# Expert feed-forward in a two-layer encoder: unsplit float32 weights in place of high and low halves

## The chip, the cores and the metric

The kernel runs on one core of a Trainium2 chip. The time is device microseconds (us) from start to end of one launch; several runs are taken and their median is used. The inputs lie in HBM in float32 and the output is float32.

## The reference, cut to what matters

A sequence of 256 tokens of width 1024 goes through two layers. Each has a mixing block (attention heads beside Fourier groups, one projection in and one out) and then a feed-forward block. Layer 0 has a dense SwiGLU, `(silu(h @ w_gate) * (h @ w_up)) @ w_down`, of inner width 3584. Layer 1 has eight experts with SwiGLUs of the same size; each token goes to its two best experts:

```python
logits = (t @ w_router).astype(jnp.float32)
top_vals, top_idx = lax.top_k(logits, TOP_K)            # TOP_K = 2 of 8
top_w = jax.nn.softmax(top_vals, axis=-1)
for e in range(N_EXPERTS):
    out = out + gates[:, e:e + 1] * swiglu(t, e_gate[e], e_up[e], e_down[e])
```

256 tokens times two choices are 512 places over eight experts. Every expert's weights (3 x 1024 x 3584 floats, 44 MB) have to be read once; an expert with more than 128 places is run twice and read twice.

## The kernel before

**Granules and jobs.** All weights pass as granules of 1 MiB, [128 partitions x 2048 floats], that is, four blocks of 128 x 512. Layer 0 has 9 + 42 granules, layer 1 has 9 and then one *job* of 42 granules per expert, or two for an expert with over 128 tokens (`moe_base` = 60 is the first granule of job 0). A job has seven inner chunks of 512: two granules of gate, two of up, two of down for each. It takes up to 128 tokens. A flag in `jobtab`, read by every engine at the start of a job (L274), says whether it has more than 64 (`wide == 1`).

**Split weights.** TensorE multiplies here in the fast format float32r. To keep float32's accuracy a granule is split: ScalarE copies it, rounded, to `whi` (`split_hi`, L960), VectorE subtracts that from the original and writes `wlo` (`split_lo`, which goes through `tt`, L1261). Three buffers of each go round (`SPL`). The tokens are split too. A wide job (`swiglu` with `f is mo`) forms each product in three matmuls, high x high, high x low, low x high (`mm3`, all through `mm`, L496). A narrow job (`packed`) puts the high and the low part of 64 tokens side by side in the 128 columns of the array and needs two matmuls, one with `whi` and one with `wlo`; `fold_T` adds the two halves and transposes. One granule of the six of a chunk, the first of down, is not split in a narrow job: `down_full` multiplies plain float32 `actf` with plain float32 `raw[:, 1]`. Its stationary operand has 64 columns and its outputs go alternately to rows 0-63 and 64-127 of a PSUM bank, that is, to the two halves of the array's columns.

**Buffers and loads.** SyncE issues every weight DMA, in the order of the granules (L319 inside `load`). Granules 0 to 5 of a job go to five *near* slots (`NSLOT`; slot 0 serves granules 0 and 5), granules 6 to 41 to a ring of six (`RAW`). A slot is written again when VectorE has split what was in it (`lo_ready`) and, for ring slot 1, when `down_full` has used it (`w_used`). Granules 0 and 1 of a job are split ahead, at the end of the job before (`AHEAD`, `before_last`).

**Around the granules.** At the start of a job TensorE does two gate granules, then `scatter`: four float32 matmuls of 512 columns that bring the last job's outputs back to token order; VectorE adds them to `xs` (`add_x`). Near the end of a job `gather` collects the tokens of the next one, two halves of eight float32 matmuls of 128 columns, with the transpose of the last chunk between them; then come the two last down granules. ScalarE and VectorE copy and split the gathered tokens (`x_hi`, `x_lo`). In each chunk a wide job also has four transposes (`act_T`, L690), a narrow one two `fold_T` of four small float32 matmuls each.

The functions that the change touches, and those that call them:

Of the kernel before, what the change touches and what calls it, by code (L numbers as in the profile page):

```python
# [27 lines left out]
P = 128  # L28
# [19 lines left out]
AHEAD = 2  # L48
# [33 lines left out]
def build_trunk(nc, x, positions, norm_mix, w_in, q_norm, k_norm, sink, w_fmix, g_attn_out,  # L82
                g_fourier_out, w_out, norm_ffn, ffn_gate, ffn_up, ffn_down, w_router,
                e_gate, e_up, e_down, consts, out):
    with ExitStack() as ctx:
# [63 lines left out]
        xT = hT[:].rearrange("p v k s -> p (v k s)")[:, 0:2 * KD * P].rearrange("p (k s v) -> p k s v", k=KD, v=2)  # L149
        xP = hT[:].rearrange("p v k s -> p (v k s)")[:, 0:2 * KD * P].rearrange("p (k c) -> p k c", k=KD)  # L150
        actP = actT[:].rearrange("p v t b s -> p (v t b s)")[:, 0:4 * P].rearrange("p (b v s) -> p b v s", b=4, v=2)
        actPk = actT[:].rearrange("p v t b s -> p (v t b s)")[:, 0:4 * P].rearrange("p (b c) -> p b c", b=4)
# [107 lines left out]
        sel_s, gth_s, xhi_s, xlo_s = sem("sel_ready"), sem("gathered"), sem("job_x_hi"), sem("job_x_lo")  # L260
# [43 lines left out]
        def _(sp):  # L304
# [7 lines left out]
            def used_raw(g):  # L312

                sp.wait_ge(w_used, g - RAW + 1)
# [66 lines left out]
            def job_start(n, w):  # L381
                wg, wu, wd = w
                base = n * JOBG + moe_base
                for i, s in enumerate([up_gran(w_, j, h) for w_, j in ((wg, 0), (wu, 0), (wg, 1)) for h in range(2)]):
                    if isinstance(n, int):
                        if i == 0:
                            sp.wait_ge(h_s, 20)
                        if i == 4:
                            sp.wait_ge(h_s, 24)
                    elif i < NSLOT:  # L390
                        sp.wait_ge(lo_ready, base - JOBG + (i if i else NSLOT) + 1)
                    if i == NSLOT:
                        sp.wait_ge(lo_ready, base + 1)
                    load(near_raw[i % NSLOT], s, near_landed[i % NSLOT])
                for i, s in enumerate(lap_srcs(w, 1) + [up_gran(wg, 2, 0), up_gran(wg, 2, 1)]):
                    sp.wait_ge(lo_ready, base - RAW + i + 1)
                    if i == 1 and not isinstance(n, int):
                        sp.wait_ge(w_used, base - RAW + 2)
                    put(i, s)

            def job_rest(n, w):
                wg, wu, wd = w
                base = n * JOBG + moe_base
                with sp.Fori(0, LAPS - 2) as j:
                    for i, s in enumerate(lap_srcs(w, j + 2) + [up_gran(wg, j + 3, 0), up_gran(wg, j + 3, 1)]):
                        slot_free(base + 2 * RAW + j * 6 + i)
                        if i == 1:
                            used_raw(base + 2 * RAW + j * 6 + 1)
                        put(i, s)
                for i, s in enumerate(lap_srcs(w, LAPS) + [down_gran(wd, JF - 1, 0), down_gran(wd, JF - 1, 1)]):  # L410
                    slot_free(base + LAPS * RAW + i)
                    if i == 1:
                        used_raw(base + LAPS * RAW + 1)
# [11 lines left out]

            for i in range(AHEAD):
                sp.wait_ge(lo_ready, (njobs - 1) * JOBG + moe_base + i + 1)
                sp.sem_inc(near_landed[i], 16)
# [65 lines left out]
        def _(pe):  # L494
# [269 lines left out]
            def packed(base, lap, n7, after_gate0, before_last, y_free, tokens):  # L764

                def proj(g, i, half, to_bank, first=False):

                    pe.wait_ge(lo_ready, g + 1)
                    for b in range(4):
                        k = 4 * half + b  # L770
                        whb, wlb = block_of((moe_base + i) % SPL, b)
# [23 lines left out]
                def down_full(j, first):  # L795

                    pe.wait_ge(landed[1], (lap + j + 2) * 16)
                    pe.wait_ge(mo.lo, (n7 + j) * 2 + 1)
                    for c in range(2):
                        for b in range(2):  # L800
                            m = mm(bank[4 + c][b * HALFP:(b + 1) * HALFP, :], actf[:, b, :],
                                   raw[:, 1, (2 * b + c) * 512:(2 * b + c + 1) * 512], first, False)
                    m.then_inc(w_used, 1)

                def down_split(j, g, i, half, last):

                    pe.wait_ge(lo_ready, g + 1)
                    pe.wait_ge(mo.lo, (n7 + j) * 2 + 2)
                    for kk in range(2):
                        for c in range(2):  # L810
                            whb, wlb = block_of((moe_base + i) % SPL, 2 * kk + c)
                            a = actPk[:, 2 * half + kk, :]
                            mm(bank[4 + c][:], a, whb, False, False)
                            m = mm(bank[4 + c][:], a, wlb, False, last and half == 1 and kk == 1)
                    m.then_inc(w_used, 1)

                proj(base, 0, 0, 0, True)
                proj(base + 1, 1, 1, 0, True)
                after_gate0()
                proj(base + 2, 2, 0, 2)  # L820
                gate_T(0)
                proj(base + 3, 3, 1, 2)

                def body(j, first):
                    g = base + 4 + j * 6
                    proj(g, 4, 0, 0)
                    up_T(j)
                    proj(g + 1, 5, 1, 0)
                    proj(g + 2, 6, 0, 2)
                    if first:  # L830
                        y_free()
                    down_full(j, first)
                    down_split(j, g + 4, 8, 1, False)
                    gate_T(j + 1)
                    proj(g + 5, 9, 1, 2)
                body(0, True)
                with pe.Fori(1, JF - 1) as j:
                    body(j, False)
# [3 lines left out]
                for half in range(2):  # L842
                    down_split(JF - 1, base + JOBG - 2 + half, JOBG - 2 + half, half, True)
# [69 lines left out]
            with pe.Fori(0, njobs) as n:  # L913
# [16 lines left out]
                def job_split(k, t=0):  # L930
                    if k % 4 == 0:
                        pe.wait_ge(xlo_s, n * 2 + k // 4 + 1)

                with pe.If(wide == 1):
                    swiglu(mo, 1, lambda k, t: xT[:, k, :, 0], lambda k, t: xT[:, k, :, 1],
                           n * JOBG + moe_base, moe_base, n * JF, after_gate0=scatter_last,
                           before_last=gather_next, y_free=y_free, tokens=job_split)
                with pe.Else():
                    packed(n * JOBG + moe_base, n * LAPS + moe_base // RAW - 1, n * JF,
# [7 lines left out]
        def _(act):  # L947
# [56 lines left out]
            def mix(l):  # L1004
# [81 lines left out]
                his(b + 8, b + 9)  # L1086
# [7 lines left out]
            def swiglu(f, tiles, base, off0, granule, n7, start=None, before_last=None, done=0):  # L1094
# [12 lines left out]
                if start:  # L1107
                    start()
# [14 lines left out]
                if before_last:  # L1123
                    sp_(JOBG - 12, 2)
                    before_last(0)
                actT_hi(f, tiles, n7 + JF - 1)
                if before_last:
                    before_last(1)
                    sp_(JOBG - 11, 2)
# [19 lines left out]
            his(moe_base + 1)  # L1149
            def x_hi(n, half):  # L1150
                act.wait_ge(gth_s, n * 2 + half + 1)
                nc.scalar.activation(xT[:, 4 * half:4 * half + 4, :, 0],
                                     bank[half][:].rearrange("p (k s) -> p k s", k=4), ACT.Copy).then_inc(xhi_s, 1)

# [4 lines left out]
            def packed(base, granule, n7, start, before_last):  # L1159

                def sp_(i, extra=0, count=1, granules=None):
# [605 lines left out]
```

## Time and profile before

| | us |
|---|---|
| median of 3 runs | 1550.78 (1550.15 to 1551.8) |
| the profiled execution | 1551.35 |
| its span, first to last instruction | 1549.5 |
| TensorE matmuls busy | 1440.1 (93%) |
| VectorE busy | 1135.8 (73%) |
| ScalarE busy | 965.0 (62%) |

Layer 0, the second mixing block and the router fill the first 470 us of the span, the jobs the rest. TensorE's name in the rows is PE (PEld for its loads of the stationary operand), VectorE's DVE, ScalarE's ACT, SyncE's SP (SPq where it issues). `x8` is a count of merged records; a float32 matmul leaves two records, a float32r one. A piece in square brackets is the idle time ahead and what ended it.

### The profile page before, as it was taken

What the parts mean: (1) busy time and instruction counts of PE and PEld (TensorE: products, weight loads), DVE (VectorE), ACT (ScalarE), POOL (GpSimd) and SP (SyncE); (2) the same over time, 40 slices, a digit from 0 to 9 for tenths busy, and PEclk for the clock granted to TensorE, in tenths of its full rate; (3) what the DMA queues carried; (4) which work ended last, traced back from release to release, by engine and by line L of the source; (5) the groups of instructions that cost most, each with busy time, mean ns of one, the idle gap of its engine ahead of it and who ended that gap; (6) DMA issues with size and microseconds to landing.
All of it is one profiled execution on the core that took longest, in us unless ns stands there. A gap on an engine that the chain in (4) does not pass through costs nothing.

```text
span 1549.5 us, 20101 instructions
## 1 busy us (share of the span) xinstructions
PE 1440.1 (93%) x6756; PEld 1121.3 (72%) x6757; DVE 1135.8 (73%) x925; ACT 965.0 (62%) x888; POOL 11.4 (1%) x24
## 2 busy tenths in 40 slices
PE   7989999999878989999999999899899999998997
PEld 5778888877776666677887887666666888666665
DVE  4665445444857878878887987877887987887877
ACT  4654333344636767766775776676676676767775
POOL 0010000000000000000000000000000000000000
PEclk9999999999979999999999999999999999999999
DMA  9275555551063999998998899899999899899995
GB/s 336 101 125 203 195 184 185 186 187 70 5 262 137 396 400 361 397 400 326 370 374 311 327 356 393 316 396 393 381 397 392 318 371 376 317 400 389 386 397 219
DMA packets 180561, 466.26 MB, mean 301 GB/s; under 512 B 7447, under 2 KB 9623, under 8 KB 162488
## 3 DMA queue, kind: packets, MB, share of 16 engines
q1 hardware_dynamic: 179408, 462.66, 79.7%
q0 software_dynamic: 1120, 3.25, 1.5%
q8 instruction: 16, 0.26, 0.1%
q14 instruction: 9, 0.07, 0.0%
q10 hardware_dynamic: 8, 0.00, 0.0%
HBM read 464.84 MB, written 1.05 MB: 301 GB/s over the span
## 4 chain that ended last, share of the span: by engine, by line
PE 61%; DVE 13%; DMA 9%; issue 8%; ACT 7%; SPq 0%; DVEq 0%; ACTq 0%
PE bank L496 60%; DVE wlo L1261 9%; DMA raw<-in_e_down_dram 8%; ACT whi L960 6%; DVE xs L1261 1%; PE bank L690 1%; DVE hT L1261 1%; DVE actT L1261 1%; PE bank L519 1%; SPq L319 0%; DVE probs L1261 0%; DVE probs L1593 0%; ACT hT L998 0%; PE bank L638 0%; ACT probs L1059 0%
## 5 line engine op out<-in xcount | busy, mean ns | idle before, releaser
L1261 DVE TENSOR_TENSOR wlo<-raw,whi 128x2048 fp32r<-128x2048 f32 (+1 forms) x349 | 791.9, 2283 | 233.4 <-ACT whi L960 231.1
L960 ACT ACTIVATE whi<-raw 128x2048 fp32r<-128x2048 f32 x347 | 661.4, 1913 | 282.9 <-PE bank L496 223.8
L496 PE MATMUL bank<-whi,hT 128*128 128x512 f32 (+1 forms) x2112 | 736.3, 399 | 40.9 <-DVE wlo L1261 32.4
L496 PE MATMUL bank<-wlo,hT 128*128 128x512 f32 (+1 forms) x1392 | 543.3, 390 | 0.0
L496 PEld LDWEIGHTS bank<-whi,hT 128*128 128x128 f32 x2112 | 400.2, 191 | 148.9 <-DVE wlo L1261 47.6
L496 PEld LDWEIGHTS bank<-wlo,hT 128*128 128x128 f32 x1392 | 264.9, 190 | 50.6 <-issue 2.1
L496 PE MATMUL bank<-whi,actT 128*128 128x512 f32 x752 | 257.9, 397 | 40.2 <-DVE actT L1261 40.0
L496 PEld LDWEIGHTS bank<-whi,actT 128*128 128x128 f32 x752 | 141.1, 188 | 103.3 <-DVE wlo L1261 69.6
L496 PE MATMUL bank<-wlo,actT 128*128 128x512 f32 x472 | 185.3, 393 | 0.0
L496 PEld LDWEIGHTS bank<-cst,zs 128*128 128x128 f32 x704 | 97.6, 195 | 13.7 <-issue 7.7
L496 PE MATMUL bank<-cst,zs 128*128 128x64 f32 (+1 forms) x704 | 101.6, 288 | 0.0
L496 PEld LDWEIGHTS bank<-wlo,actT 128*128 128x128 f32 x472 | 88.7, 188 | 17.6
L496 PE MATMUL bank<-raw,zs 128*64 128x512 f32 x288 | 69.7, 605 | 0.0
L1261 DVE TENSOR_TENSOR wlo<-side,whi 128x2048 fp32r<-128x2048 f32 x18 | 41.2, 2286 | 23.5 <-ACT whi L960 23.5
L1091 ACT ACTIVATE actT<-bank 128x512 fp32r<-128x512 f32 x35 | 20.3, 598 | 58.1 <-PE bank L690 58.1
L1104 ACT ACTIVATE probs<-bank 128x512 f32<-128x512 f32 x35 | 20.2, 598 | 42.7 <-PE bank L496 42.7
L1261 DVE TENSOR_TENSOR wlo<-probsT,whi 128x2048 fp32r<-128x2048 f32 x19 | 43.3, 2280 | 2.7 <-ACT whi L960 2.7
L496 PE MATMUL bank<-probs 128*128 128x512 f32 (+2 forms) x86 | 40.3, 610 | 4.6 <-DMA probs<-in_norm_mix_dram 3.2
L496 PE MATMUL bank<-probs,hs 128*128 128x128 f32 x320 | 41.2, 285 | 3.3 <-DVE probs L1586 3.3
L960 ACT ACTIVATE whi<-probsT 128x2048 fp32r<-128x2048 f32 x19 | 36.3, 1909 | 11.6 <-PE bank L496 11.6
L496 PEld LDWEIGHTS bank<-probs,hs 128*128 128x128 f32 x320 | 39.9, 201 | 4.1 <-DVE probs L1586 3.4
L496 PEld LDWEIGHTS bank<-raw,zs 128*64 128x64 f32 x288 | 17.5, 136 | 33.4 <-issue 33.4
(154 smaller groups left out, 768.6 us busy)
## 6 DMA issues: line engine op xcount, KB each, us to landing
raw<-in_e_down_dram SPq DMA_DIRECT2D x126, 1024.0 KB, 7.7
raw<-in_e_up_dram SPq DMA_DIRECT2D x108, 1024.0 KB, 8.6
raw<-in_e_gate_dram SPq DMA_DIRECT2D x90, 1024.0 KB, 8.8
probsT<-in_e_gate_dram SPq DMA_DIRECT2D x18, 1024.0 KB, 6.3
raw<-in_ffn_gate_dram SPq DMA_DIRECT2D x14, 1024.0 KB, 5.1
raw<-in_ffn_up_dram SPq DMA_DIRECT2D x14, 1024.0 KB, 5.0
raw<-in_ffn_down_dram SPq DMA_DIRECT2D x14, 1024.0 KB, 4.8
raw<-in_w_in_dram SPq DMA_DIRECT2D x9, 1024.0 KB, 5.2
```

Of the source, the lines that this page charges most:

```text
L496: return nc.tensor.matmul(o, a, b, start=start, stop=stop)
L519: m = nc.tensor.transpose(bank[i][:, k * P:(k + 1) * P], hs[:, t, at_:at_ + P], ident)
L690: m = nc.tensor.transpose(bank[4 - tiles + t][:, b * P:(b + 1) * P], down_rows(actg[:, t, :], b), ident)
L960: nc.scalar.activation(whi[:, off % SPL, :], src, ACT.Copy).then_inc(hi_ready, count)
L1091: nc.scalar.activation(actThi[:, t].rearrange("p b s -> p (b s)"), bank[4 - tiles + t][:], ACT.Copy).then_inc(f.hi, 2 // tiles)
L1104: nc.scalar.activation(actg[:, t, :], bank[t][:], ACT.Silu).then_inc(f.silu, 2 // tiles)
L1261: return nc.vector.tensor_tensor(o, a, b, op)
```

## The change

In layer 1's jobs no weight and no token is split any more. Both kinds of job multiply plain float32 with plain float32, straight out of the buffers in which the DMA landed. The dense layer and the mixing blocks keep the split.

- A narrow job uses the form of `down_full` for all its granules: 64 stationary columns (`xF` or `actf`), outputs alternately in rows 0-63 and 64-127.
- A wide job has a new function `large` with 128 stationary columns (`xW`, `actW`).
- ScalarE only copies the gathered tokens (`x_copy`, now at the start of the job that uses them), the outputs, and what lies between the products. VectorE only multiplies, adds and selects.
- TensorE waits for the DMA (`landed_granule`), not for VectorE. SyncE writes a slot again when TensorE has used what was in it (`used`), for all slots. That holds for near slot 0 too: granule 5 of a job is issued once granule 0 of the same job has been used.
- Granules 60 and 61 are not split in the mixing block and after the router, and what counted them (`AHEAD`) is gone.
- `fold` pairs rows p and p + 64 where it paired 2p and 2p + 1.

```diff
-            def used_raw(g):
-                sp.wait_ge(w_used, g - RAW + 1)
+            def used(g):
+                sp.wait_ge(w_used, g + 1)
...
                     elif i < NSLOT:
-                        sp.wait_ge(lo_ready, base - JOBG + (i if i else NSLOT) + 1)
+                        used(base - JOBG + (i if i else NSLOT))
                     if i == NSLOT:
-                        sp.wait_ge(lo_ready, base + 1)
+                        used(base)
                     load(near_raw[i % NSLOT], s, near_landed[i % NSLOT])
                 for i, s in enumerate(lap_srcs(w, 1) + [up_gran(wg, 2, 0), up_gran(wg, 2, 1)]):
-                    sp.wait_ge(lo_ready, base - RAW + i + 1)
-                    if i == 1 and not isinstance(n, int):
-                        sp.wait_ge(w_used, base - RAW + 2)
+                    used(base - RAW + i)
                     put(i, s)
...
# TensorE, narrow jobs
-                        mm(bank[to_bank][:], xP[:, k, 0:P], whb, half == 0 and b == 0, False)
-                        m = mm(bank[to_bank][:], xP[:, k, 0:P], wlb, False, half == 1 and b == 3)
+                        rows_ = slice((b % 2) * HALFP, (b % 2 + 1) * HALFP)
+                        m = mm(bank[to_bank][rows_, :], xF[:, k, :], w[:, b * 512:(b + 1) * 512],
+                               half == 0 and b < 2, half == 1 and b >= 2)
...
# TensorE, wide jobs (new function large)
+                    for b in range(4):
+                        k = 4 * half + b
+                        if first:
+                            tokens(k)
+                        m = mm(bank[to_bank][:], xW[:, k, :], w[:, b * 512:(b + 1) * 512],
+                               half == 0 and b == 0, half == 1 and b == 3)
+                    m.then_inc(w_used, 1)
...
# ScalarE, start of a job
+            def x_copy(n, to, width):
+                for half in range(2):
+                    act.wait_ge(gth_s, n * 2 + half + 1)
+                    copy(to[:, 4 * half:4 * half + 4, :],
+                         bank[half][:].rearrange("p (k s) -> p k s", k=4)[:, :, 0:width], x_in_s)
```

The order of the work on TensorE inside a chunk stays as it was in both kinds of job: gate half, transpose or fold, gate half, up half, two down granules, (fold), up half.

## Rows read from the trace of the kernel before

**Rows 1.** The page: GB/s that the DMA moved in 40 slices of the span.

```profile
GB/s 336 101 125 203 195 184 185 186 187 70 5 262 137 396 400 361 397 400 326 370 374 311 327 356 393 316 396 393 381 397 392 318 371 376 317 400 389 386 397 219
```

**Rows 2.** Windows, by job: from:to, length, engines' busy time (xcount), clock, DMA share, GB/s.

```profile
467.40:582.80 115.40, 102.76 (x486) 74.19 (x486) 87.10 (x64) 79.23 (x71) 0.00 (x0) 0.98 0.82 311
582.80:695.50 112.70, 102.18 (x490) 73.97 (x489) 90.89 (x65) 79.77 (x69) 0.00 (x0) 1.00 1.01 386
695.50:822.20 126.70, 124.81 (x553) 101.69 (x551) 110.96 (x72) 90.45 (x61) 0.00 (x0) 1.00 0.96 359
822.20:951.90 129.70, 127.88 (x572) 104.96 (x572) 109.42 (x72) 89.51 (x62) 0.00 (x0) 1.00 0.90 340
...
1180.50:1307.20 126.70, 124.80 (x553) 101.67 (x551) 110.99 (x72) 90.47 (x62) 0.00 (x0) 1.00 0.95 359
...
1422.70:1535.60 112.90, 102.09 (x490) 74.01 (x490) 90.88 (x65) 79.95 (x69) 0.00 (x0) 1.00 0.96 368
```

**Rows 3.** The page: the chain that ended last, by line; VectorE's splits. Waits in total.

```profile
PE bank L496 60%; DVE wlo L1261 9%; DMA raw<-in_e_down_dram 8%; ACT whi L960 6%; DVE xs L1261 1%; PE bank L690 1%; DVE hT L1261 1%; DVE actT L1261 1%; PE bank L519 1%; SPq L319 0%; DVE probs L1261 0%; DVE probs L1593 0%; ACT hT L998 0%; PE bank L638 0%; ACT probs L1059 0%
L1261 DVE TENSOR_TENSOR wlo<-raw,whi 128x2048 fp32r<-128x2048 f32 (+1 forms) x349 | 791.9, 2283 | 233.4 <-ACT whi L960 231.1
...
PEld bank L496 <- DVE wlo L1261: 117.2, 102, 3.3
```

**Rows 4.** ScalarE's timeline in a wide job: silu of two successive chunks (start, length).

```profile
740.76 0.60 ACT L1104 ACTIVATE probs<-bank 128x512 f32<-128x512 f32 x1 [0.39 <-PE bank L496]
...
757.91 0.60 ACT L1104 ACTIVATE probs<-bank 128x512 f32<-128x512 f32 x1 [0.39 <-PE bank L496]
```

**Rows 5.** TensorE's timeline in a wide job: scatter, transposes, the matmul behind each.

```profile
707.54 3.60 PE L496 MATMUL bank<-probs 128*128 128x512 f32 x8
710.57 0.79 PE L496 MATMUL bank<-whi,hT 128*128 128x512 f32 x1
...
719.97 0.74 PE L690 MATMUL bank<-cst,probs 128*128 128x128 f32 x4 [0.45 <-DVE probs L1261]
720.47 0.48 PE L496 MATMUL bank<-whi,hT 128*128 128x512 f32 x1
```

**Rows 6.** Timeline of TensorE and its loads: one `down_full` of a narrow job.

```profile
609.20 1.94 PE L496 MATMUL bank<-raw,zs 128*64 128x512 f32 x8
...
609.68 0.14 PEld L496 LDWEIGHTS bank<-raw,zs 128*64 128x64 f32 x2 [0.29 <-issue]
610.11 0.14 PEld L496 LDWEIGHTS bank<-raw,zs 128*64 128x64 f32 x2 [0.29 <-issue]
```

**Rows 7.** TensorE's timeline at a narrow job's end: fold, second gather, first down granule.

```profile
580.76 1.05 PE L496 MATMUL bank<-cst,zs 128*128 128x64 f32 x8
581.65 2.00 PE L496 MATMUL bank<-probs,hs 128*128 128x128 f32 x16
583.46 0.47 PE L496 MATMUL bank<-whi,actT 128*128 128x512 f32 x1
```

**Rows 8.** Windows with the DMA queues full, columns as in rows 2.

```profile
680.00:690.00 10.00, 8.07 (x39) 5.14 (x38) 7.16 (x6) 6.42 (x5) 0.00 (x0) 1.00 1.02 408
620.00:690.00 70.00, 62.96 (x301) 45.03 (x301) 55.86 (x40) 49.66 (x41) 0.00 (x0) 1.00 1.04 400
450.00:470.00 20.00, 14.22 (x70) 13.48 (x70) 11.73 (x60) 5.01 (x6) 0.00 (x0) 0.55 1.04 398
```

**Rows 9.** DMA issues at 493 us, onto empty queues: KB, us from issue to landing.

```profile
raw<-in_e_up_dram SPq DMA_DIRECT2D x1, 1024.0 KB, 4.9
```

**Rows 10.** Job 0's start: load of granule 4; TensorE's first granule; clock.

```profile
448.11 0.37 SPq L319 DMA_DIRECT2D side<-in_e_gate_dram  x1
...
473.57 0.49 PE L496 MATMUL bank<-whi,hT 128*128 128x512 f32 x1 [2.38 <-DVE wlo L1261]
...
475.00:480.00 5.00, 5.00 (x15) 3.66 (x14) 2.29 (x1) 2.17 (x3) 0.00 (x0) 0.69 0.00 0
```

**Rows 11.** TensorE's timeline at the end: the last matmul of the last job.

```profile
1540.16 0.39 PE L496 MATMUL bank<-wlo,actT 128*128 128x512 f32 x1
```

More of the change, by code:

```diff
@@ L47 @@
 GW = 2048
-AHEAD = 2
 RAW, SPL = 6, 3
@@ L793, in up_T, with down_half @@
                     fold_T(ucopy, 256)
-                def down_full(j, first):
-                    pe.wait_ge(landed[1], (lap + j + 2) * 16)
-                    pe.wait_ge(mo.lo, (n7 + j) * 2 + 1)
+                def down_half(j, i, half, extra=0, first=False, last=False):
+                    w = landed_granule(i, extra)
+                    pe.wait_ge(mo.lo, (n7 + j) * 2 + 2)
                     for c in range(2):
-                        for b in range(2):
-                            m = mm(bank[4 + c][b * HALFP:(b + 1) * HALFP, :], actf[:, b, :],
-                                   raw[:, 1, (2 * b + c) * 512:(2 * b + c + 1) * 512], first, False)
-                    m.then_inc(w_used, 1)
@@ L805, in down_split @@
[L805 to L815, printed above, removed]
@@ L817, in packed @@
-                proj(base, 0, 0, 0, True)
-                proj(base + 1, 1, 1, 0, True)
+                        for kk in range(2):
+                            rows_ = slice(kk * HALFP, (kk + 1) * HALFP)
+                            m = mm(bank[4 + c][rows_, :], actf[:, 2 * half + kk, :],
+                                   w[:, (2 * kk + c) * 512:(2 * kk + c + 1) * 512],
+                                   first and half == 0, last and half == 1)
+                    m.then_inc(w_used, 1)
+                proj(0, 0, 0, first=True)
@@ L839, in packed @@
+                with pe.Fori(0, JF - 2) as lap:
+                    body(lap + 1, 10, lap)
                 before_last(0)
@@ L1157, in y_copy, with large, silu, act_in @@
                     copy(ysb[:, c * 512:(c + 1) * 512], bank[4 + c][:], yc_s)
-            def packed(base, granule, n7, start, before_last):
-                def sp_(i, extra=0, count=1, granules=None):
-                    split_hi(base + i + extra * 6, moe_base + i, granule(i, extra), count, granules)
+            def x_copy(n, to, width):
+                for half in range(2):
+                    act.wait_ge(gth_s, n * 2 + half + 1)
+                    copy(to[:, 4 * half:4 * half + 4, :],
+                         bank[half][:].rearrange("p (k s) -> p k s", k=4)[:, :, 0:width], x_in_s)
+            def large(base, n7, start):
+                def silu(granules):
+                    act.wait_ge(w_used, granules)
+                    nc.scalar.activation(actg[:, 0, :], bank[0][:], ACT.Silu).then_inc(mo.silu, 2)
+                def act_in(j):
+                    act.wait_ge(mo.T, (n7 + j) * 2 + 2)
+                    nc.scalar.activation(actW.rearrange("p b s -> p (b s)"), bank[3][:], ACT.Copy).then_inc(mo.lo, 2)
+                start()
+                silu(base + 2)
+                with act.Fori(0, JF - 1) as j:
+                    act_in(j)
+                    silu(base + j * 6 + 6)
+                act_in(JF - 1)
+            def packed(base, n7, start):
                 def gate_copy(j, granules):
@@ L1664, in _ @@
             router()
-            for half in range(2):
-                x_lo(0, half)
-            los(moe_base + 1)
             dve.wait_ge(rowc_s, 2)
```

264 lines of the change are left out of this document (100 added, 164 removed).

## The prediction, made before the change was run

> **What bounds the kernel now.** I read the GB/s line first. Up to slice 12 the DMA moves 100 to 200 GB/s, and from slice 13 on mostly 360 to 400 [rows 1]. The change touches only that second stretch, so I cut it into its jobs, which the starts of ScalarE's copies of the gathered tokens mark. There are nine, 42 granules each, in the order narrow, narrow, wide, wide, narrow, narrow, wide, narrow, narrow: only the third, fourth and seventh have 553 to 572 matmul records and take 126.7, 129.7 and 126.7 us; a narrow one takes 112.7 to 115.7 [rows 2]. I write N and W for them; a pair N,N takes 228.1 us (467.4 to 695.5).
>
> Each kind has its own limit. In W TensorE is busy 124.8 of 126.7 us, and the DMA moves 359 GB/s [rows 2]. One chunk of W follows the other after 757.91 - 740.76 = 17.15 us [rows 4], seven of them are 120.1 us, and scatter and gather make the rest. So W is bound by TensorE. In N TensorE is busy 102 of 112.7 us, with waits for VectorE's low halves (117.2 us over the whole span [rows 3]), and the DMA already moves 386 GB/s [rows 2], where it reached 398 to 400 with full queues and 408 in its best 10 us [rows 8]. So N is near the DMA's limit before the change: 42 MiB at 400 GB/s are 42 x 2.62 = 110.1 us of 112.7. The chain of waits has 60% TensorE, 15% splits and 8% DMA, which is this mixture [rows 3].
>
> **What the change does to a wide job.** It takes every split off ScalarE (1.9 us each) and VectorE (2.29 us each [rows 3]); neither is on W's path, so that brings nothing there. TensorE's work per block changes from three float32r matmuls to one float32 matmul. A float32 matmul of 512 columns stands in the trace: scatter is four of them, each with another load of its stationary operand, eight records. It starts at 707.54; the matmul behind it is recorded at 710.57 with 0.79 us where its like behind others takes 0.39 to 0.40, so it really began some 0.40 later, at 710.97 [rows 5]. That is 3.43/4 = 0.857 us for each; I take 3.41 for a granule of four, the small rest being scatter's end. Four transposes take 720.47 - 719.97 = 0.50 us [rows 5]. A chunk becomes 6 x 3.41 + 0.50 = 20.96 us in place of 17.15. A job becomes 7 x 20.96 = 146.7, plus scatter 3.4, two gathers of 583.46 - 581.65 = 1.81 [rows 7], and 0.4 for waits as at 719.97: **154.1 us**, 27 more than 126.7. Behind the transposes ScalarE copies 512 columns (0.6 us, as the silu of rows 4), which two up and gate granules of 3.41 cover. The DMA needs 2.62 us for what takes TensorE 3.41, so it is not late. From below a granule could cost no less than 8 x 0.42 = 3.39; from above I allow 0.1 us for a load laid bare at each granule (a first matmul behind a wait takes 0.48 to 0.50, not 0.39 [rows 5]), 4 us a job.
>
> **What it does to a narrow job.** Every granule now has the form of `down_full`, whose eight records take 1.94 us from first start to last end, in four pairs 0.43 apart [rows 6]: the two column halves do run side by side. Back to back that is 1.72 to 1.77; I take 1.74. TensorE's work is 42 x 1.74 = 73.1, 14 folds of 581.65 - 580.76 = 0.89 with a little for the change of tile (0.95) = 13.3, scatter 3.4 and gathers 3.6, together 93.4 us. That is under the 110.1 us of the DMA, so the DMA sets N's length, and what counts is when it stands still.
>
> SyncE issues in order. The near slots 0 to 4 are free early, so those granules of the next job are issued right behind granule 41 of this one; then SyncE waits for granule 0 of the new job to be *used*, with the ring's refill queued behind that wait. Behind a W or at the start all five have landed by then and the DMA stands idle. Inside a pair it still has some of the five in its queue, and nothing is lost. Pair: granule 0 used after 1.74 + 0.15; granule 5 lands 4.9 us later, as a lone issue did [rows 9]; granules 6 to 81 at 2.62 each are 199.1. There granule 81 (39 of the second job) has landed. Behind it TensorE has its 1.74, gather, fold, gather (1.81 + 0.95 + 1.81) and two down granules, 9.8 us. The sum is 1.9 + 4.9 + 199.1 + 9.8 = **215.7 us**, 12.4 less than 228.1. I checked that the ring of six suffices: granule 12 waits for granule 6, which is used about 19 us into a job, while the DMA has work on granules 5 to 11 until about 1.9 + 2.3 + 18.3 = 22.5 us. The two folds, the ScalarE copies and VectorE's product lie a granule or more ahead of their use; the copies of the tokens, now at the job's start on ScalarE, lie beside the last two down granules (3.5 us in N, 6.8 in W).
>
> The Trainium skill ("DMA: Bandwidth & Descriptors", "Where 436 GB/s comes from") states that a load can approach the 435 GB/s of the 16 SBUF ports. By that, an estimate from the page, a granule takes 2.41 us and the three pairs lose another 3 x 76 x 0.21 = 48 us. The trace does not reach that rate: 398 GB/s with VectorE and ScalarE little busy, 400 with both at work [rows 8], so taking their reads away should not raise it. I keep 2.62 and make the faster transfer a rival.
>
> **Start and end.** Before, TensorE began granule 0 at 473.57 [rows 10], released by VectorE's split. Now it waits for ScalarE's `x_copy`, behind two row copies and a table load that end near 473.5: I take 474.7. Bounds: 473.6 with nothing in the way; 478 if the clock, 0.69 in the stretch behind [rows 10], makes the first two granules twice as long. Only granules 0 to 4 are loaded by then (the last issued at 448.11 [rows 10]), as behind a W, so the first pair has the same sum. The split of granule 60 that VectorE loses ahead of the router is covered by TensorE's matmuls. The end is unchanged: from the last matmul's end (1540.16 + 0.39 [rows 11]) to the span's end, 1549.5 - 1540.5 = 9.0 us.
>
> **Sum.** 474.7 + 3 x 215.7 + 3 x 154.1 + 9.0 = 474.7 + 647.1 + 462.3 + 9.0 = 1593.1 us of span. The profiled execution has 1551.35 - 1549.5 = 1.85 around its span, hence 1594.9, against its own 1551.35: +43.6. It lies 0.57 above the median, so the median comes to **1594**. In short: three pairs give back 37 us, three wide jobs cost 80.
>
> **Rivals.**
> 1. *The transfer gets faster (the other side).* Place: the pairs, in the 76 granules between restart and last gather. Price: 228 us of total for each us per granule. The forecast turns to "no change" where a granule takes 2.62 - 43.6/228 = 2.43 us, which is 432 GB/s, and down to TensorE's own 93.4 us a job (pair 186.8) the total would be 1594 - 3 x 28.9 = 1507. For it: ScalarE and VectorE drop over half of their SBUF traffic. Against it: the 398 of rows 8 with little of that traffic, and a best 10 us of 408. The page cited above speaks for it. Chance 0.06, somewhere in 1507 to 1565.
> 2. *The wide jobs pay more.* If each of a W's 168 matmuls lays its load bare by 0.1 us, as one behind a wait does [rows 5], a job takes 17 us more: 1594 + 3 x 17 = 1645. Against it: eight records of scatter show no such gap. Chance 0.07 for 1613 to 1650.
> 3. *The clock falls in narrow jobs.* TensorE now waits for transfers there: 93.4 of 108 us busy, where it was 102 of 112.7. At half clock N takes 187 us: 474.7 + 6 x 187 + 462.3 + 9 + 1.9 = 2070. In rows 10 the clock was 0.69 behind the idle time of the router. Against it: 1.00 in all N jobs but the first, with waits of the same kind [rows 2]. Chance 0.03.
> 4. *The two halves do not overlap in the gate and up granules*, so that the change doesn't do what it says. Then a granule takes 3.41 and N 93.4 + 42 x 1.67 = 163.5: 1929. Against it: `down_full` has the same shapes, alternation and shared bank [rows 6]. Chance 0.02.
>
> **How the numbers follow.** The forecast has 0.82, with a range of its own from 1583 (2.57 us a granule as at 408 GB/s: -11) to 1612 (the 390 GB/s or so of whole jobs, 2.69 us: +16). Taking in the lower part of rival 2 and a start 3 us off either way, the range for 8 times in 10 is 1576 to 1620. A measurement of this kernel can tell 0.2% (3 us) from no change. Faster by more: 0.05, the larger part of rival 1. Within 0.2%: 0.01. Slower: 0.94, forecast, rivals 2 to 4 and the rest of rival 1.
>
> **What would show it.** Right: a chunk of W 21.0 us apart in ScalarE's silus and W jobs of 154; pairs N,N of 216 with 400 GB/s in all but their first 5 us; TensorE's waits there put down to DMA; pairs of records 0.43 us apart; ScalarE and VectorE far below half busy in the jobs. Wrong: a W chunk under 18 us, a granule under 2.5 us in transfer, or a clock under 1.00 in N. A GB/s line that dips inside a pair would say that the ring of six is too short for a slot held until use.

## The result

The changed kernel takes 1607.28 us (median of 4 runs, 1603.58 to 1610.52); the kernel before, beside it on the same chip, 1551.29 (4 runs, 1550.15 to 1556.67). The ratio is 1.0353, with a 95% interval of 1.0316 to 1.039. The forecast was 1594 with a range of 1576 to 1620: slower, as forecast, but 13 us more than forecast. The profiled execution took 1609.88 us with a span of 1608.0.

The page of the changed kernel has rows that answer to [rows 1] and [rows 3], here with the busy line of the engines ahead. Work on the chain that ended last is given as shares of the span.

```profile
PE 1515.9 (94%) x6252; PEld 824.8 (51%) x6253; DVE 336.5 (21%) x498; ACT 320.5 (20%) x500; POOL 11.5 (1%) x24
GB/s 344 84 137 215 183 186 181 184 142 53 96 37 381 397 399 397 400 396 266 297 319 222 302 296 311 327 400 395 400 396 400 287 296 310 297 398 400 396 400 273
PE 73%; DMA 22%; ACT 1%; DVE 1%; SPq 1%; issue 1%; ACTq 0%; DVEq 0%
L1265 DVE TENSOR_TENSOR wlo<-raw,whi 128x2048 fp32r<-128x2048 f32 (+1 forms) x61 | 137.2, 2255 | 101.8 <-ACT whi L996 101.4
```

VectorE fell from 1135.8 us busy to 336.5, ScalarE from 965.0 to 320.5. VectorE makes 61 low halves where it made 349 [rows 3], and its splits, 9% of the chain before, are 0% of it now. The DMA rose from 8% of it to 22%. So the kernel now has only two limits in its jobs, and the GB/s line shows them as two levels: 395 to 400 where the DMA is the limit, 266 to 327 where TensorE is, with one slice of 222.

The windows show the same two levels job by job, as in [rows 2]. They are cut where TensorE starts the first granule of each: pair, wide, wide, pair, wide, pair (from:to, length, busy time and records of each engine, granted clock, DMA share, GB/s).

```profile
479.04:699.36 220.32, 202.91 (x976) 81.61 (x976) 16.52 (x40) 26.25 (x51) 0.00 (x0) 0.99 1.02 389
699.36:853.96 154.60, 154.60 (x407) 72.36 (x406) 10.12 (x20) 10.54 (x18) 0.00 (x0) 1.00 0.84 300
853.96:1008.54 154.58, 154.58 (x406) 72.06 (x404) 10.12 (x20) 10.14 (x18) 0.00 (x0) 1.00 0.81 285
1008.54:1226.33 217.79, 201.01 (x978) 81.03 (x977) 16.51 (x40) 26.23 (x50) 0.00 (x0) 1.00 1.02 392
1226.33:1381.01 154.68, 154.68 (x407) 72.17 (x405) 10.12 (x20) 10.15 (x18) 0.00 (x0) 1.00 0.85 303
1381.01:1599.10 218.09, 200.88 (x977) 81.03 (x976) 16.52 (x40) 25.04 (x48) 0.00 (x0) 1.00 0.99 380
```

In a wide job TensorE has no idle time at all (154.60 of 154.60) and the DMA has room. In a pair TensorE is busy 201 of 218 us, and the DMA is full.

The windows of [rows 2] are cut elsewhere, at ScalarE's copies, so these can't be subtracted from those job by job. The kernel before has the first granules of its first two wide jobs, and of the pair behind them, here:

```profile
701.84 0.50 PE L496 MATMUL bank<-whi,hT 128*128 128x512 f32 x1 [1.37 <-DVE wlo L1261]
831.59 0.39 PE L496 MATMUL bank<-whi,hT 128*128 128x512 f32 x1
961.24 0.39 PE L496 MATMUL bank<-whi,hT 128*128 128x512 f32 x1
```

Cut in this way its wide jobs take 129.7 us each, all three alike, and its pairs 228.3 (from 473.57), 225.6 and 224.0. A wide job now costs 24.9 us more, three of them 74.7; the pairs save 8.0, 7.8 and 5.9 us, together 21.6. The net of the jobs is 53 us, where the forecast had 43.

Two windows inside pairs, with the DMA queues full, answer to [rows 8]:

```profile
1030.00:1100.00 70.00, 63.54 (x308) 24.29 (x304) 3.42 (x11) 7.89 (x15) 0.00 (x0) 1.00 1.04 399
1120.00:1190.00 70.00, 64.06 (x305) 24.69 (x303) 6.98 (x17) 7.29 (x14) 0.00 (x0) 1.00 1.04 397
```

And TensorE's timeline there shows what it waits for (start, length, idle time ahead in brackets):

```profile
1189.98 1.94 PE L485 MATMUL bank<-raw,zs 128*64 128x512 f32 x8
1192.44 1.94 PE L485 MATMUL bank<-raw,zs 128*64 128x512 f32 x8 [0.52 <-DMA raw<-in_e_up_dram]
1194.93 1.94 PE L485 MATMUL bank<-raw,zs 128*64 128x512 f32 x8 [0.55 <-DMA raw<-in_e_down_dram]
1197.42 1.94 PE L485 MATMUL bank<-raw,zs 128*64 128x512 f32 x8 [0.56 <-DMA raw<-in_e_down_dram]
1199.29 1.16 PE L485 MATMUL bank<-cst,zs 128*128 128x64 f32 x8
1200.38 1.94 PE L485 MATMUL bank<-raw,zs 128*64 128x512 f32 x8
1202.84 1.94 PE L485 MATMUL bank<-raw,zs 128*64 128x512 f32 x8 [0.52 <-DMA raw<-in_e_gate_dram]
```

Granules come 2.5 us apart and most find TensorE waiting for their transfer; the ones behind a fold (x8 of `cst`), which gave them time to land, don't. TensorE's own work is 1.7 to 1.8 of those 2.5 us.

### The profile page after: what moved, and what is told of

Read it like the earlier page. It is cut to its first block, busy times and chain, and to the rows that moved or that the text cites. A ratio compares the mean times of both kernels' runs of the same rounds, so it can differ in the third digit from the quotient of the medians.

```text
span 1608.0 us, 17103 instructions
## 1 busy us (share of the span) xinstructions
PE 1515.9 (94%) x6252; PEld 824.8 (51%) x6253; DVE 336.5 (21%) x498; ACT 320.5 (20%) x500; POOL 11.5 (1%) x24
## 4 chain that ended last, share of the span: by engine, by line
PE 73%; DMA 22%; ACT 1%; DVE 1%; SPq 1%; issue 1%; ACTq 0%; DVEq 0%
PE bank L485 72%; DMA raw<-in_e_down_dram 22%; PE bank L679 1%; SPq L317 1%; PE bank L508 1%; ACT hT L1034 0%; DVE hT L1265 0%; PE bank L627 0%; ACT probs L1095 0%; DVE wlo L1265 0%; DVE probsT L1396 0%; ACT zs L1038 0%; DVE xs L1265 0%; DMA probs<-in_norm_mix_dram 0%; DVE probs L1265 0%
## 5 line engine op out<-in xcount | busy, mean ns | idle before, releaser
L485 PE MATMUL bank<-raw,zs 128*64 128x512 f32 (+1 forms) x2592 | 783.8, 599 | 51.4 <-DMA raw<-in_e_down_dram 29.2
L485 PEld LDWEIGHTS bank<-raw,zs 128*64 128x64 f32 (+1 forms) x2592 | 271.5, 154 | 491.1 <-issue 344.9
L485 PE MATMUL bank<-whi,hT 128*128 128x512 f32 (+1 forms) x768 | 236.1, 386 | 11.4 <-DVE hT L1265 6.9
L485 PEld LDWEIGHTS bank<-whi,hT 128*128 128x128 f32 x768 | 143.4, 190 | 42.0 <-DVE wlo L1265 6.0
L1265 DVE TENSOR_TENSOR wlo<-raw,whi 128x2048 fp32r<-128x2048 f32 (+1 forms) x61 | 137.2, 2255 | 101.8 <-ACT whi L996 101.4
L485 PE MATMUL bank<-wlo,hT 128*128 128x512 f32 (+1 forms) x384 | 147.0, 383 | 0.0
L996 ACT ACTIVATE whi<-raw 128x2048 fp32r<-128x2048 f32 x59 | 112.5, 1919 | 93.2 <-PE bank L485 93.2
L485 PEld LDWEIGHTS bank<-wlo,hT 128*128 128x128 f32 x384 | 72.8, 190 | 13.4
L485 PE MATMUL bank<-whi,actT 128*128 128x512 f32 x224 | 71.6, 396 | 0.9 <-DVE actT L1265 0.9
L485 PE MATMUL bank<-wlo,actT 128*128 128x512 f32 x112 | 44.7, 399 | 0.0
## 6 DMA issues: line engine op xcount, KB each, us to landing
raw<-in_e_up_dram SPq DMA_DIRECT2D x108, 1024.0 KB, 12.1
```

The source lines that it names most:

```text
L485: return nc.tensor.matmul(o, a, b, start=start, stop=stop)
L996: nc.scalar.activation(whi[:, off % SPL, :], src, ACT.Copy).then_inc(hi_ready, count)
L1265: return nc.vector.tensor_tensor(o, a, b, op)
```

## The experiments

The theory behind the first four: a wide job is bound by TensorE's float32 matmuls, 3.4 us a granule, a pair by the DMA at 400 GB/s and by the moments at which the DMA stands still. In the traces I mark jobs by the start of scatter (the eight records `bank<-probs 128*128 128x512`), which lies at a fixed place of each job. After's are at 484.32, 592.11, 706.34, 860.82, 1012.12, 1119.11, 1233.30, 1384.59, 1491.65 and 1600.56. A step from a wide to a narrow scatter is 151.3 and not 154.5, since two granules that lie ahead of scatter are shorter in the narrow job, and the step out of a pair is longer by the same.

### The narrow half of the change alone

A wide job keeps its split weights and tokens; a narrow one is as after. Slots are freed when TensorE has used them, in both.

```diff
 # TensorE, wide jobs
-    large(n * JOBG + moe_base, lambda i, extra: job_granule(n, i, extra), n * JF, ...)
+    swiglu(mo, 1, lambda k, t: xT[:, k, :, 0], lambda k, t: xT[:, k, :, 1],
+           n * JOBG + moe_base, moe_base, n * JF, after_gate0=scatter_last,
+           before_last=gather_next, y_free=y_free, tokens=job_split)
 # ScalarE and VectorE, wide jobs: x_hi / x_lo and the splits of all 42 granules again
```

> One part of the change alone: narrow jobs in plain float32 as after the change, wide jobs split into high and low halves as before it (their first two granules now split at the job's own start). Theory: the wide jobs cost 28 us each because a float32 block takes 0.853 us of TensorE where three float32r matmuls take 0.70, and nothing else; then a wide job falls from 154.6 to 127 to 131 us (2 to 4 us for the splits at its start), a narrow pair stays at 218, and the kernel comes to about 1607 - 3 x 25.5 = 1530 us, 1522 to 1538, faster than before the change. Rival: the shorter pairs of the changed kernel live on the slack that slow wide jobs give the transfers; then a pair goes back to 228 here and the kernel to about 1560.

Measured: 1532.17 us (6 runs, 1529.81 to 1534.27), a ratio to before of 0.9859 with an interval of 0.9833 to 0.9886. This version is faster than both kernels, by 20 us and by 75, and lies where the theory had it (1522 to 1538). Its windows, from scatter to scatter, for a wide job and the pair behind it (same columns):

```profile
832.57:959.19 126.62, 125.82 (x565) 101.20 (x564) 101.50 (x66) 83.37 (x57) 0.00 (x0) 1.00 0.94 346
959.19:1066.15 106.96, 99.90 (x490) 40.80 (x488) 8.25 (x20) 12.90 (x25) 0.00 (x0) 1.00 1.04 398
1066.15:1181.38 115.23, 103.35 (x499) 43.86 (x498) 16.15 (x25) 18.57 (x28) 0.00 (x0) 1.00 1.04 397
```

The wide jobs are back at before's length: 128.7 us from first granule to first granule, against 129.7. The narrow job behind one takes 106.96 as after's 106.99 (1119.11 - 1012.12): it gained nothing from the slow wide job ahead of it and loses nothing without it, so the rival that the pairs live on the wide jobs' slack falls. From the first to the last scatter this kernel takes 1043.0 us, after 1116.2, before 1063.0 (1541.89 - 478.92). So the wide jobs' part of the change costs 73 us, and the narrow part alone gains 20: 17 in the pairs and 3 in the wide jobs. The 17 are 4.4 less than the 21.6 that after's pairs gave back, and TensorE's timeline at the end of a pair has the reason:

```profile
1169.79 3.65 PE L486 MATMUL bank<-raw,zs 128*64 128x512 f32 x16
1175.61 0.51 PE L486 MATMUL bank<-whi,hT 128*128 128x512 f32 x1 [2.17 <-DVE hT L1284]
```

Behind the pair's last two down granules TensorE waits 2.17 us for VectorE to split the tokens of the wide job. The same wait stands behind the first pair; the third has no wide job behind it.

### Half of every load

Each granule's DMA brings only half of its columns, so half of the products use old data and the output isn't the reference's. TensorE's instructions are the same.

```diff
+            def part(dst, src, done):
+                k = src.shape[1] // 2
+                load(dst[:, 0:GW // 2], src[:, 0:k], done)
...
-                    put(i, s)
+                    part(raw[:, i, :], s, landed[i])
```

> Each weight DMA of the jobs brings only the first half of its granule (the other half of the weights is left out of the result); TensorE's work stays. Theory: the transfer rate sets the narrow jobs, and without it TensorE does, at 93.4 us by the prediction's sum (94 to 97 with folds of 1.09 as measured): a pair of 188 to 194 us, wide jobs unchanged at 154.6, the kernel near 1607 - 3 x 27 = 1526. Rival: TensorE or a wait between engines sets the narrow jobs; then pairs stay near 218 and the kernel at 1602 to 1608.

Measured: 1529.77 us (one run). The step between the two scatters of a pair is 96.82 us in each of the three pairs (after 107.0 in the later two), those of wide jobs 154.5 and 151.3 as in after. The window of the first narrow job:

```profile
477.51:574.33 96.82, 96.82 (x491) 41.99 (x489) 8.25 (x20) 12.90 (x25) 0.00 (x0) 1.00 0.69 226
```

TensorE is busy for all of it, with the DMA at 226 GB/s. From first granule to first granule the second pair takes 193.8 us, inside the 188 to 194 of the expectation (the first 195.5). So TensorE's idle time in a pair was the DMA's, and a wide job owes it nothing. TensorE's own work in a narrow job is 96.8, where the forecast had 93.4.

### Granule 5 behind the ring's refill

Granule 5 waits for granule 0 of its own job to be used, and the refill of the ring stands behind that wait. Here the order is turned round, so that behind a wide job the DMA need not stand still for it.

```diff
-                    if i == NSLOT:
-                        used(base)
-                    load(near_raw[i % NSLOT], s, near_landed[i % NSLOT])
+                    if i < NSLOT:
+                        load(near_raw[i % NSLOT], s, near_landed[i % NSLOT])
+                    else:
+                        fifth = s
...
                     put(i, s)
+                used(base)
+                load(near_raw[0], fifth, near_landed[0])
```

> SyncE issues granule 5 of a job behind the ring's refill instead of ahead of it, so that the DMA no longer stands still for some 15 us between a wide job and the narrow one behind it. Theory (the number of slots counts, not the pause): with the ring full at the start the DMA pauses later, until granule 6 has been used about 19 us into the job; a pair changes by -1 us, the kernel stays within 4 us of the changed one's 1602 to 1608. Rival (the pause itself is what the pair pays): six granules more are there at the start of each pair, 3 x 15.7 us less, about 1558.

Measured: 1646.0 us (4 runs, 1642.71 to 1650.46), a ratio of 1.0599 (1.056 to 1.0638), 39 us slower than after. Both expectations missed. A narrow job behind a wide one did get shorter, 105.6 in place of 107.0. But the step of the second job of a pair grew from 114.2 to 124.3 and 123.7 (the last from 108.9 to 118.7), and that of a wide job behind a pair from 154.5 to 161.9 and from 151.3 to 158.8. TensorE's timeline at the start of the second job of a pair, and windows of the same stretch:

```profile
1138.57 1.16 PE L488 MATMUL bank<-cst,zs 128*128 128x64 f32 x8
1151.54 3.68 PE L488 MATMUL bank<-probsT,zs 128*64 128x512 f32 x8 [11.82 <-DMA probsT<-in_e_gate_dram]
1155.01 5.97 PE L488 MATMUL bank<-raw,zs 128*64 128x512 f32 x24
```

```profile
1142.00:1147.00 5.00, 0.00 (x0) 0.00 (x0) 0.00 (x0) 0.00 (x0) 0.00 (x0) 0.57 1.05 387
1147.00:1152.00 5.00, 0.46 (x2) 0.30 (x4) 0.00 (x0) 0.00 (x0) 0.00 (x0) 0.50 0.72 266
1152.00:1157.00 5.00, 5.00 (x16) 1.38 (x14) 0.00 (x0) 0.60 (x1) 0.00 (x0) 0.57 0.00 0
```

`probsT` holds granule 5. Its load, issued at 1136.88, stands behind the ring's six in a DMA queue that is full at that point, and lands 14.6 us later. TensorE stands for 11.8 us, and its granted clock falls in that time, so that the next granule takes 3.68 us for 1.94. By then every slot is full, and the DMA stands still in its turn (0 GB/s from 1152 to 1157) until TensorE has used one. My theory counted only the empty queue behind a wide job, which is where it does help. A part of the 39 us is the clock and not the order of the loads. And the stop that was to go is shorter than the 15 us that I gave it. In after, ahead of the second pair, the DMA moves (columns as before):

```profile
998.54:1003.54 5.00, 5.00 (x34) 3.99 (x33) 0.07 (x1) 1.29 (x3) 0.00 (x0) 1.00 0.79 290
1003.54:1008.54 5.00, 5.00 (x13) 1.91 (x11) 0.00 (x0) 0.00 (x0) 0.00 (x0) 1.00 0.00 0
1008.54:1013.54 5.00, 5.00 (x21) 1.76 (x21) 0.26 (x1) 1.68 (x3) 0.00 (x0) 1.00 0.33 95
```

That is a stop of some 8 us, from 1003.7 to 1011.7.

### A shorter ring with six near slots

Six near slots, each with its own buffer, and a ring of four in place of six. The idle time at `used(base)` goes; in place of it granule 10 waits for granule 6 to be used.

```diff
-NEAR, NSLOT = 6, 5
+NEAR, NSLOT = 6, 6
+RING = 4
...
-                    if i == NSLOT:
-                        used(base)
...
+                for i in range(NEAR + RING, JOBG):
+                    q = (i - NEAR) % RING
+                    used(base + i - RING)
+                    load(ring_raw[q], job_src(w, i), job_landed[q])
...
# TensorE: the loop over chunks is unrolled in both kinds of job
-                body(0, 4, 0)
-                with pe.Fori(0, JF - 2) as lap:
-                    body(lap + 1, 10, lap)
+                for j in range(JF - 1):
+                    body(j, 4 + 6 * j, 0)
```

> The changed kernel with a ring of four slots in the jobs instead of six, and six near slots of their own, so that no load waits for granule 0 of its own job. The code is unrolled, TensorE's order stays. Theory (behind a wide job the transfers have only as much start as there are slots): ten granules are there at the start of a pair and the DMA goes on when granule 6 has been used, 19.4 us in; a pair is 19.4 + 2.3 + 72 x 2.62 + 9.8 = 220.1 by the prediction's way, 4.4 more than the 215.7 there and so 222 where 218 was measured; wide jobs stay at 154.6; the kernel 13 us above the unchanged order, 1615 to 1621. Rival one (slots do not matter while the queue is fed): within 3 us of 1602 to 1608. Rival two (four slots, each held until used, starve the DMA): under 380 GB/s inside the pairs, over 1640.

Measured: 1636.64 us (4 runs, 1631.56 to 1636.74), a ratio of 1.0522 (1.0486 to 1.0559). Slower, as the theory had it, but by 29 us and not 13. The scatter steps of wide jobs stayed at 151.3 to 154.5; the pairs grew by 6.0, 11.5 (1248.05 - 1015.34 = 232.7 against after's 221.2) and 12.1. Windows of its second pair:

```profile
1015.00:1025.00 10.00, 10.00 (x42) 4.00 (x40) 2.77 (x4) 1.58 (x3) 0.00 (x0) 1.00 1.03 404
1025.00:1030.00 5.00, 5.00 (x28) 2.22 (x26) 1.64 (x4) 0.60 (x1) 0.00 (x0) 1.00 0.07 23
1030.00:1035.00 5.00, 5.00 (x28) 2.22 (x26) 0.00 (x0) 0.19 (x1) 0.00 (x0) 1.00 0.67 218
...
1140.00:1148.00 8.00, 8.00 (x42) 3.14 (x40) 1.64 (x4) 1.47 (x3) 0.00 (x0) 1.00 0.41 156
1148.00:1153.00 5.00, 5.00 (x28) 2.16 (x26) 0.00 (x0) 0.34 (x1) 0.00 (x0) 1.00 0.69 228
```

The DMA runs out twice in the pair, for some 7 us each time, from about 1025 and from about 1143. Both times SyncE's next issue (1030.55, 1148.41) is that of granule 10, which waits until granule 6 has been used: behind granule 5 only four loads are ahead, 10.5 us of transfer, and TensorE needs 6 x 1.75, a scatter and a fold, 15 us, to reach granule 6. With the ring of six neither is there: after's windows inside pairs have 399 and 397.

But the ring of four isn't all that this kernel has changed. TensorE at the start of the second pair's second job, and the page's row on loads of instructions (packets, MB, share), here (first) and in after:

```profile
1127.92 3.30 PE L494 MATMUL bank<-probsT,zs 128*64 128x512 f32 x8 [4.03 <-issue]
```

```profile
q8 instruction: 36, 0.59, 0.1%
q8 instruction: 15, 0.25, 0.1%
```

TensorE stands for 4.03 us, and not for weights: granule 0 had landed at 1121.07. The unrolled code needs 36 loads of instructions for after's 15, and one of them starts at 1124.0, inside this wait. The granted clock is low behind it, and the job's scatter begins 5.28 us after its first granule where after needs 3.53. Together these are 5.8 us. The third pair has the same (3.98 us of waiting at its middle, a load of instructions at 1508.2, 6.29 us to the scatter, together 6.7); the first pair has neither. Taken off, the pairs' growth of 6.0, 11.5 and 12.1 becomes 6.0, 5.7 and 5.4. So the ring itself costs some 6 us a pair, about 17 of the 29, where the expectation had 4.4. That the unrolled code makes the waits fits the records; no run tests it alone. The wait also delays the use of granule 6, so that a part of the second stop is its work: in the first pair the rate falls only to 363 and 280 GB/s there (605 to 615), some 2 us of transfer.

### The column halves without alternation

In after each granule's four blocks go to column halves 0, 1, 0, 1. Here they go 0, 0, 1, 1, so that two successive matmuls stand in the same half.

```diff
# gate and up
-                    for b in range(4):
+                    for b in (0, 2, 1, 3):
...
# down
-                    for c in range(2):
-                        for kk in range(2):
+                    for kk in range(2):
+                        for c in range(2):
```

> In narrow jobs the four matmuls of a granule go to the column halves in the order first, first, second, second instead of alternately. Theory (only neighbours in the queue overlap): a granule takes 2.6 to 3.0 us of TensorE instead of 1.74, a narrow job 129 to 146, TensorE becomes their bound, and the kernel comes to about 1607 + 3 x (258 to 292 - 218) = 1730 to 1830. Rival (each half works through its own queue): no change, 1602 to 1608, eight records still in 1.94 us.

Measured: 1602.74 us (one run) with a span of 1600.9, what after's faster runs take. Two granules back to back, which in that kernel and in after stand between two folds:

```profile
1024.46 3.70 PE L485 MATMUL bank<-raw,zs 128*64 128x512 f32 x16
1028.10 1.16 PE L485 MATMUL bank<-cst,zs 128*128 128x64 f32 x8
```

```profile
1031.48 3.65 PE L485 MATMUL bank<-raw,zs 128*64 128x512 f32 x16
1035.06 1.16 PE L485 MATMUL bank<-cst,zs 128*128 128x64 f32 x8
```

3.64 us from start to start without alternation (first fence), 3.58 with it. The order does not matter, as the rival had it; the theory asked for 2.6 to 3.0 us a granule. That each half takes its own matmuls as if from a queue of its own would explain it. So would matmuls of 64 stationary columns that take half the time in whichever half they stand: no run puts all four blocks into one half, and this stays open.

### The changed kernel once more

No edit: more runs of after, to learn whether its later start is a part of the change.

> The changed kernel once more beside the ring of four. Jobs as before: pairs 218, wide jobs 154.6. If the part of the first profile ahead of the jobs (router reached at 453.8 us instead of 447.1) was the clock of that one execution, it is reached at 445 to 454 here too, with clock under 1.00 between 385 and 420 us where it is late; if the change delays it, at 453 to 454 again. 1602 to 1612.

Measured: 1603.53 us (4 runs, 1602.5 to 1610.31), a ratio of 1.0333 (1.0294 to 1.0373). The profiled execution has a span of 1601.3, 6.7 less than after's first. The difference stands ahead of the jobs. Its window from 400 to 405 us, in the second mixing block:

```profile
400.00:405.00 5.00, 5.00 (x40) 4.58 (x39) 4.90 (x9) 2.56 (x9) 0.00 (x0) 1.00 0.00 0
```

and the same window in the first profile of after:

```profile
400.00:405.00 5.00, 5.00 (x13) 3.52 (x12) 4.90 (x9) 1.88 (x7) 0.00 (x0) 0.50 0.00 0
```

The granted clock was 1.00 here and 0.50 there, one level of TensorE's clock (2.4 GHz) and the other (1.2). From 395 to 420 it stays at 1.00 in the one and is 0.72, 0.50, 0.76, 0.93 and 0.73 in the other. The router's logits start at 447.30 here, at 453.78 in the first profile, at 447.06 before. The jobs are the same: first to last scatter 1115.95 against 1116.24. So 6.5 us of the forecast's miss against the profiled execution is a difference from run to run, and not the change. What makes the clock fall in that block in some executions is open; kernels with the same code there had it (453.78, 451.13 with the ring of four, 450.36 in the narrow half alone) and did not (447.98, 445.36, 446.42).

## Why the prediction was right, and where it was wrong

The mechanism held (each kind of job has its own limit, TensorE in a wide one and the DMA in a narrow one), and so did the sign. By its own sum of 1593.1 us of span, against the 1608.0 measured, 14.9 us are to be placed.

1. **A wide job, 154.1.** Measured 154.6. The chunk was forecast at 20.96 us; ScalarE's silus, as in [rows 4], are 762.93 - 741.86 = 21.07 apart (3.43 a granule and not 3.41), and seven chunks make the 0.5 and a little more. Three jobs miss by 1.5 us.

```profile
741.86 0.60 ACT L1195 ACTIVATE zs<-bank 128x512 f32<-128x512 f32 x1 [17.04 <-PE bank L679]
...
762.93 0.60 ACT L1195 ACTIVATE zs<-bank 128x512 f32<-128x512 f32 x1 [17.03 <-PE bank L679]
```

   Rival 2, a load laid bare at each matmul, asked for 17 us more a job. TensorE shows none of it, and half the loads changed nothing. It falls.

2. **A pair, 215.7.** Mis-sized by 2.1 and 2.4 in the second and third, 4.6 in the first. Each term was a little short. SyncE's queue at the start of the second pair:

```profile
988.58 4.05 SPq L317 DMA_DIRECT2D side<-in_e_gate_dram  x1
1010.65 0.37 SPq L317 DMA_DIRECT2D probsT<-in_e_gate_dram  x1
1011.20 0.38 SPq L317 DMA_DIRECT2D raw<-in_e_up_dram  x1
```

   Nothing is issued between granule 4 (988.58) and granule 5 (1010.65), as the forecast said: it waits for granule 0 to be used, 2.1 us after the job's start at 1008.54 (forecast 1.9). Granule 5 lands 5.2 us later, not 4.9 [rows 9], the 76 transfers take 200.1 us (2.63 each and not 2.62, 1.0 us more), and the end behind the last landing is 10.45, not 9.8. The first pair begins with TensorE's clock low (its first two granules take 5.3 us, where they take 3.6 elsewhere) and has 1.7 of its miss from that. Had the DMA stood still anywhere else, 399 and 397 GB/s would not stand there. That the ring of six is long enough, and four is not, the experiment with four slots shows.

3. **TensorE's work in a narrow job, 93.4.** Measured 96.8 with half loads. The mis-sized term is the fold. I took 0.95 from [rows 7], where it stands between a wait and a gather. Between granules in column halves eight records take 1.08 to 1.09 us from start to start (1199.29 to 1200.38), and the last granule ahead of it costs 0.15 more: two granules take 3.58 us and four 7.01, which is 1.715 for each and 0.15 for the end of the row. Some 1.24 x 14 in place of 0.95 x 14 is 4.1 us more, and 42 granules of 1.715 in place of 1.74 are 1.0 less; together 3.1 of the 3.4. This cost nothing here, since the DMA sets the pair.

4. **Start, 474.7.** Measured 479.04. Its two parts miss in opposite directions. The logits came 6.7 us later than before, by the low clock in the mixing block, which the repeated run shows to be no part of the change (6.5 us between two executions of the same kernel). The way from the logits to granule 0 was 25.3 us and not 27.6 as forecast. So the term was too long by 2.4, and was hit by a clock that I had not put into the range but as "3 us off". The tail took 8.9 (forecast 9.0).

The deviations are 4.3 + 4.6 + 2.1 + 2.4 + 1.5 = 14.9.

5. **"Three pairs give back 37, three wide jobs cost 80."** Cut alike in both kernels, they gave back 21.6 and cost 74.7. The forecast took 126.7 us for a wide job from a window that starts and ends at ScalarE's copies; from first granule to first granule it was 129.7, so the cost of the three was set 6 us too high. It took 228.1 for each pair, where the second and third had 225.6 and 224.0, which is 6.5 us; the other 9.1 are those of point 2. Neither slip touches the sum of 1593.1, which is made of lengths and not of differences.

**The rivals.** The faster transfer (1) needed 2.43 us a granule. In a pair VectorE's busy share fell from 81% [rows 2] to 8%, ScalarE's from 71% to 12%, and the transfer stayed at 2.63, 397 to 399 GB/s. The reads had taken nothing from the DMA. The forecast had leaned on 398 GB/s in a stretch with VectorE "little busy", and it was not: it was busy 11.73 of those 20 us [rows 8]. Only the changed kernel, with VectorE at 3.42 of 70 us, shows it. The 435 GB/s of "DMA: Bandwidth & Descriptors" of the Trainium skill, section "Where 436 GB/s comes from", were not reached over any five us read here; the best had 429 (the ring of four, 1040 to 1045). The fallen clock (3) asked for 187 us a job: the granted clock is 1.00 in both later pairs. The halves that don't overlap (4) asked for 3.41 us a granule: four granules take 7.01 from start to start, 1023.38 to 1030.39.

## What to carry over

Look for the limit of each kind of job, not of the kernel: the same edit gained 20 us by its part in the jobs that the DMA and VectorE bound and lost 73 by its part in those that TensorE bound, because there a granule's float32 matmuls take 3.43 us where its three sets of float32r ones took 2.8 together. Taking work off an engine that nothing waits for brings nothing, and taking it off a busy one brings only the distance to the next limit (here 386 to 400 GB/s). When a queue that is issued in order feeds the limit, count how many issues lie ahead of each wait at both kinds of boundary, with the queue empty and with it full; an order that gains 1.4 us at one can cost 10 at the other. Cut the windows of two kernels at the same instruction before one is subtracted from the other. And when an experiment has to unroll a loop, look for the waits that the longer code brings before the difference is put down to the edit.

## What the runs showed of the hardware that was not expected

**The order in which the column halves are served made no difference.** Four matmuls ordered 0, 0, 1, 1 take as long as 0, 1, 0, 1: 3.64 and 3.58 us for two granules. If the halves overlap and each matmul could only start behind the one before it, the second half's first would start with the first half's second, 0.86 us late, and the stretch would be about 4.4, an estimate from the 0.86 us of a matmul. The Trainium skill ("TensorE: Matmul & The Clock Gate", "The mechanism") says that matmuls start and end strictly in order; by that rule, and with halves that overlap, the stretch has the 4.4, and the trace differs with its 3.64, for float32 matmuls, each of which leaves two records. If a matmul of 64 columns takes half the time in any half, which no run excludes, the rule and the 3.64 go together.

**A granule of down lands faster than one of gate or up, though both are 1 MiB.** With the queue full in after, a granule of down lands 2.49 us behind the one ahead of it, one of gate or up 2.71 us (medians of some 90 landings each). Two windows of five us, the first mostly down, the second gate and up:

```profile
1096.00:1101.00 5.00, 3.94 (x20) 0.99 (x18) 0.00 (x0) 0.60 (x1) 0.00 (x0) 1.00 1.05 428
1137.75:1142.75 5.00, 5.00 (x29) 2.41 (x28) 0.00 (x0) 0.98 (x2) 0.00 (x0) 1.00 1.05 387
```

The 397 to 400 GB/s of the long windows are a mixture of these two. In the trace the packets of down have 8192 bytes and those of gate and up 2048; that this makes the difference is likely, and no run tests it.

**Waits of some us brought the clock down.** Inside a pair the waits of 0.5 us at each granule leave it at 1.00, and so did the 2.17 us at the end of a pair in the narrow half alone. With granule 5 late the granted clock fell to 0.57 and 0.50 within the 11.8 us from 1139.7 on, and the granule behind them took 3.68 us for 1.94. Waits of 5.2 us in the wide jobs of that kernel (the one that ends at 1271.66) brought it to 0.70 and 0.62, and one of 4.03 in the ring of four was followed by 0.83 and 0.82. Such a stall cost more than its length.

**The start of a kernel can differ by 6.5 us with the same code,** by the granted clock in one block, as the repeated run shows. It is more than the change in a term that one would want to read from a single profile.
